# Hybrid decoder trunk on one core: four steps over pairs of blocks become five steps over groups of one, one and two blocks

## What was changed

The groups are now block 0, block 1 and blocks 2 and 3 in the first layer, and two pairs in the second. Each step still reads all 25 weight slots, so five sets of weights are read and not four. The trunk of block 0 runs alone, that of block 1 runs beside the 128 gather slots of block 0, and that of blocks 2 and 3 beside the 128 slots of block 1. The other two trunks run beside 256 slots as before. Where a step's own gathers are more than those of the step before it, VectorE makes three of four V sums in the part of the slots ahead of the route, and not one of two. For a single block the loops over blocks are cut to one, and projections "by feature" move 128 columns and not 256. X comes in by blocks.

```diff
@@ -29,25 +29,35 @@
 W_SLOTS = 25
 W_RING = 3
 
-PAIRS = BLOCKS // 2
-STEPS = DEPTH * PAIRS
-PAIR = 2 * P
-PER_STEP = 2 * SLOTS
-GATHERS = STEPS * PER_STEP
+
+GROUPS = [(0, 0, 1), (0, 1, 1), (0, 2, 2), (1, 0, 2), (1, 2, 2)]
+STEPS = len(GROUPS)
+MOST = 2 * P
+GATHERS = SLOTS * sum(nb for _, _, nb in GROUPS)
+
+START = [SLOTS * sum(nb for _, _, nb in GROUPS[:n]) for n in range(STEPS + 1)]
+STEP_OF = [n for n, (_, _, nb) in enumerate(GROUPS) for _ in range(nb * SLOTS)]
 U_RING, V_RING, DIAG_RING = 6, 6, 5
 LAG = TOPK + 4
 
 DIAG_LEAD, POOL_LAG = 2, 4
 
-TRUNK_AT, ROUTE_AT, DONE_AT = LAG + 2, 146, PER_STEP - 3
+
+def beside(n):
+
+    lo, hi = START[n - 1] + LAG + 2, START[n] - 3
+    return lo, lo + (hi - lo) * 53 // 100, hi
 
 
 def of_vector(t):
 
-    step, slot = divmod(t, PER_STEP)
-    if step == STEPS - 1:
+    n = STEP_OF[min(t + LAG, GATHERS - 1)] + 1
+    if n == STEPS:
         return t % 4 == 3
-    return t % 2 == 1 if TRUNK_AT <= slot + LAG < ROUTE_AT else t % 16 == 15
+    lo, route, _ = beside(n)
+    if not lo <= t + LAG < route:
+        return t % 16 == 15
+    return t % 4 != 0 if START[n + 1] - START[n] > START[n] - START[n - 1] else t % 2 == 1
 
 
 BY_VECTOR = [of_vector(t) for t in range(GATHERS)]
...
-UNITS = ([("f", m) for m in range(8)] + [("z", 0, 0), ("z", 1, 0), ("z", 0, 1), ("z", 1, 1)] + [("f", m) for m in range(8, 12)]
-         + [("sv", 0), ("sv", 1), ("kv", 0), ("kv", 1)] + [("na", 0, 0), ("na", 1, 0), ("na", 0, 1), ("na", 1, 1)])
-UNIT_SLOT = [j // 2 for j in range(24)]
-ATT = 2 * 2 * NSA_H
-
-SLOT_END = ["f1", "f3", "f5", "f7", "z10", "z11", "f9", "f11", "sv1", "kv1", "na10", "na11", "cv", "o01", "o11", "o21", "o31"]
-SLOT_END += [f"q{2 * h + 1}" for h in range(PEER_H)]
-
-
-def phases():
+def units(nb):
+
+    by_block = [b for b in range(nb)]
+    return ([("f", m) for m in range(8)] + [("z", b, i) for i in range(2) for b in by_block] + [("f", m) for m in range(8, 12)]
+            + [("sv", b) for b in by_block] + [("kv", b) for b in by_block] + [("na", b, i) for i in range(2) for b in by_block])
+
+
+def slot_of(what, *at):
+
+    if what == "f":
+        return at[0] // 2 if at[0] < 8 else S_SBQ + (at[0] - 8) // 2
+    return {"z": S_Z, "sv": S_VB, "kv": S_VB + 1, "na": S_NA}[what] + (at[1] if len(at) > 1 else 0)
+
+
+def slot_end(nb):
+
+    b = nb - 1
+    return (["f1", "f3", "f5", "f7", f"z{b}0", f"z{b}1", "f9", "f11", f"sv{b}", f"kv{b}", f"na{b}0", f"na{b}1", "cv"]
+            + [f"o{q}{b}" for q in range(4)] + [f"q{2 * h + 1}" for h in range(PEER_H)])
+
+
+def phases(nb):
...
     middle = [(x, *cost.get(x[0] if x[0] == "u" else x[:2], (0, 0))) for x in order.split()]
+    middle = [m for m in middle if m[0][0] != "u" or int(m[0][1:]) <= len(units(nb))]
...
-    att = [(f"t{k}", 2.5 if k < 8 else 3.5, .7) for k in range(ATT + 5)]
+    att = [(f"t{k}", 2.5 if k < 8 else 3.5, .7) for k in range(8 * nb + 5)]
...
-    return head + middle + cmp_ + att + tail
-
-
-PHASES = phases()
-ORDER = {name: i for i, (name, *_) in enumerate(PHASES)}
-assert len(ORDER) == len(PHASES)
-
-
-def slots():
-
-    work = np.array([max(cost) + .5 for _, *cost in PHASES])
-    at, out = ORDER["r0"], []
-    for part, lo, hi in ((work[:at], TRUNK_AT, ROUTE_AT), (work[at:], ROUTE_AT, DONE_AT)):
+    every = head + middle + cmp_ + att + tail
+    if nb == 2:
+        return every
+    of_block = ("n1t", "n1e", "xt", "xe", "xp", "dl", "cb", "de", "dm", "yp", "ya", "ys", "nt", "ne", "nc", "nd", "ng", "mt", "me", "n2t", "n2e")
+    return [(x, pe / 2, dve / 2) for x, pe, dve in every if not (x[:3] in of_block and x[3:4] == "1" or x[:2] in of_block and x[2:3] == "1")]
+
+
+PHASES = [phases(nb) for _, _, nb in GROUPS]
+ORDER = [{name: i for i, (name, *_) in enumerate(p)} for p in PHASES]
+assert all(len(o) == len(p) for o, p in zip(ORDER, PHASES))
+
+
+def slots(n):
+
+    work = np.array([max(cost) + .5 for _, *cost in PHASES[n]])
+    lo, route, hi = beside(n)
+    at, out = ORDER[n]["r0"], []
+    for part, lo, hi in ((work[:at], lo, route), (work[at:], route, hi)):
         out += list(lo + (np.cumsum(part) - part) / part.sum() * (hi - lo))
     return np.array(out)
 
 
-SLOT_OF = slots()
-
-
-PER = dict(diag1=2, carry=1, conv=8, xbc=8, dtp=1, dt_log=1, dtA=1, acs=1, ed=1, sb_ln=4, softplus=4, x_dt=2, x_dec=2,
-           xskip=2, y=2, diag2=2, diag3=2, sqq=1, rsq=1, sqc=1, rsc=1, roped=1, sgate=1, cmp_z=1, k2=1,
-           cmp_e=1, cmp_p=1, row_max=16, att_o=16, nsa_y=2, diag4=2, rs5=1, diag5=2, top=16,
-           g_sub=1, g_exp=1, gate=1, idx=1, h2=2)
+SLOT_OF = [None] + [slots(n) for n in range(1, STEPS)]
+
+
+PER = dict(carry=1, conv=8, xbc=8, dtp=1, dt_log=1, dtA=1, acs=1, ed=1, sb_ln=4, softplus=4, sqq=1, rsq=1, sqc=1, rsc=1, roped=1, sgate=1,
+           cmp_z=1, k2=1, cmp_e=1, cmp_p=1, rs5=1, top=16, g_sub=1, g_exp=1, gate=1, idx=1)
+PER_BLOCK = dict(diag1=1, x_dt=1, x_dec=1, xskip=1, y=1, diag2=1, diag3=1, diag4=1, diag5=1, row_max=8, att_o=8, nsa_y=1, h2=1)
...
-                    last = T.matmul(out[:, 0:PAIR], cols(i)[:, k, m % 2 * P:(m % 2 + 1) * P], HT[:, k, :], start=(k == 0), stop=(k == KT - 1))
+                    last = T.matmul(out[:, 0:W], cols(i)[:, k, m % 2 * P:(m % 2 + 1) * P], HT[:, k, 0:W], start=(k == 0), stop=(k == KT - 1))
...
+            def cand_at(k):
+
+                h, b = divmod(k - 6, 2)
+                return (h, b) if 0 <= h < PEER_H and b < nb else None
...
-                    m, c = k - 4, k - 6
+                    m, c, d = k - 4, cand_at(k), cand_at(k - 1)
                     if m < 2 * PEER_H:
                         h, half = divmod(m, 2)
                         wait_freed(dve, f"{n}.sc{m}")
-                        for b in range(2):
+                        for b in range(nb):
                             rows.append((sc_s[m % 2][:, b], sc_w[:, b], sv[:, h % 2, half, b], si[:, h % 2, half, b]))
-                    if 0 <= c < 2 * PEER_H:
-                        h, b = divmod(c, 2)
+                    if c:
+                        h, b = c
                         chain(tt(cand.rearrange("p (i j) -> p i j", i=TOPK), over(sv[:, h % 2, 0, b], TOPK),
                                  sv[:, h % 2, 1, b].unsqueeze(1).to_broadcast([P, TOPK, TOPK]), ALU.add))
...
-            sy.dma_start(X[:, 0:2], xb[:, 0:2]).then_inc(sig("x_in0"), 16)
+            sy.dma_start(X[:, 0:1], xb[:, 0:1]).then_inc(sig("x_in0"), 16)
...
-            for n in range(STEPS):
+            for n, (l, f, nb) in enumerate(GROUPS):
...
-                        wait_full(sy, f"{m}.{SLOT_END[j]}")
-                    sy.dma_start(w_ring[:, at_n % W_RING], w_dram[n // PAIRS, i]).then_inc(sig(f"w_in{at_n % W_RING}"), 16)
+                        wait_full(sy, f"{m}.{slot_end(GROUPS[m][2])[j]}")
+                    sy.dma_start(w_ring[:, at_n % W_RING], w_dram[l, i]).then_inc(sig(f"w_in{at_n % W_RING}"), 16)
                     if n == 0 and i == 8:
                         sy.dma_start(n2w_wide[:], param_dram[0, :, few:]).then_inc(sig("n2w_in"), 16)
-                        sy.dma_start(X[:, 2:4], xb[:, 2:4]).then_inc(sig("x_in1"), 16)
+                        for b in range(1, BLOCKS):
+                            sy.dma_start(X[:, b:b + 1], xb[:, b:b + 1]).then_inc(sig(f"x_in{b}"), 16)
             ob = out_dram.rearrange("o (b p) d -> (o p) b d", p=P)
```

More of the change, by code:

```diff
@@ L356, in nth @@
         def nth(n, name, k):
-            return n * PER[name] + k
+            return sum(PER.get(name, 0) + nb * PER_BLOCK.get(name, 0) for _, _, nb in GROUPS[:n]) + k
         class InOrder:
@@ L397, in trunk, with wide, col_of, banked @@
         quarter = [slice(b * 256, (b + 1) * 256) for b in range(4)]
[L399 to L408, removed]
+        def wide(n, kb):
+            _, f, nb = GROUPS[n]
+            return min(nb, f + nb - kb) * P
+        def col_of(n, kb):
+            return kb // 2 * 512 + kb % 2 * GROUPS[n][2] * P
+        def banked(n):
+            _, f, nb = GROUPS[n]
+            return [[(kb, col_of(n, kb) - col_of(n, lo), wide(n, kb)) for kb in range(lo, min(lo + 2, f + nb))] for lo in range(0, f + nb, 2)]
         def before(v):
             return v - VECTOR_SUMS[v], VECTOR_SUMS[v]
+        def tails(n):
+            return sum(f + nb < BLOCKS for _, f, nb in GROUPS[:n + 1])
         def phase_after(n, slot):
-            return int((SLOT_OF <= slot - (n - 1) * PER_STEP).sum()) - 1
+            return int((SLOT_OF[n] <= slot).sum()) - 1
         def tensor_tracks(pe, n):
-            l, p = divmod(n, PAIRS)
-            here = [blk[2 * p + b] for b in range(2)]
+            l, f, nb = GROUPS[n]
+            W = nb * P
             def cols(i):
@@ L464, in head @@
                         pe.wait_ge(sig("consts_in"), 16)
-                        pe.wait_ge(sig("x_in0"), 16)
-                    turned("h", b, X[:, 2 * p + b], lambda k: ("diag1", 0), "n1e")
-                for j, (what, *at_u) in enumerate(UNITS):
```

(43 more changed lines are left out.)

456 lines of the change are left out of this document (233 added, 223 removed).

## What the kernel has to compute

```python
def rms_norm(x, w):
    return x * rsqrt(mean(x * x, -1) + 1e-6) * w

def peer_ffn(h, w_q, sub_keys, u_tab, v_tab):        # h: 512 x 1024
    q = (h @ w_q).reshape(T, 8, 2, 128)              # 8 heads, two halves
    s = einsum('thpd,pkd->thpk', q, sub_keys)        # 128 keys for each half
    sv, si = top_k(s, 16)
    cand = sv[:, :, 0, :, None] + sv[:, :, 1, None, :]
    cv, ci = top_k(cand.reshape(T, 8, 256), 16)
    eidx = si0[ci // 16] * 128 + si1[ci % 16]        # 8 x 16 experts for each token
    g = softmax(cv)
    a = gelu(einsum('thkd,td->thk', u_tab[eidx], h)) # rows of 1024 floats
    return einsum('thk,thkd->td', g * a, v_tab[eidx])

for l in range(2):                                   # x: 512 tokens x 1024, float32
    h = rms_norm(x, norm1_w[l])
    z, xbc, dt, sb_qkv, nsa_q, nsa_kv, nsa_gate = split(h @ w_in[l])
    y_ssd = ssd_mixer(z, xbc, dt, ...)               # causal, state carried over chunks of 128 tokens
    y_sb  = rms_norm(stick_breaking_attention(sb_qkv), sb_out_w[l])        # causal
    y_nsa = rms_norm(nsa_attention(nsa_q, nsa_kv, nsa_gate, ...), nsa_out_w[l])  # causal
    x = x + concatenate([y_ssd, y_sb, y_nsa]) @ w_out[l]
    x = x + peer_ffn(rms_norm(x, norm2_w[l]), peer_w_q[l], sub_keys[l], u_tab[l], v_tab[l])
```

## The kernel as it stood

| | |
|---|---|
| time, median of 3 runs | 3413.87 us (3402.57 to 3432.38) |
| profiled execution | 3414.77 us, span 3413.0 us |
| TensorE (PE) busy | 2684.7 us, 79% |
| VectorE (DVE) busy | 2351.8 us, 69% |
| GpSimd (POOL) busy | 2261.3 us, 66% |
| ScalarE (ACT) busy | 768.8 us, 23% |
| DMA | 1187.53 MB, mean 348 GB/s; rows of U and V 1073.87 MB, the rest 111.72 MB |
| first gather issued | 395.3 us |

### One profiled run, no edit

How to read it: one execution, slowest core, us unless ns; L and a number is a source line. 1 busy time by engine, 2 the same in 40 slices (tenths; PEclk the granted TensorE clock), 3 DMA queues, 4 the chain that set the end, 5 groups by cost and what they waited for, 6 DMA issues and landing times.

```text
span 3413.0 us, 30404 instructions
## 1 busy us (share of the span) xinstructions
PE 2684.7 (79%) x9120; PEld 1566.9 (46%) x9120; DVE 2351.8 (69%) x5335; ACT 768.8 (23%) x1848; POOL 2261.3 (66%) x2059
## 2 busy tenths in 40 slices
PE   8888079898987689888987679988987666667666
PEld 7677057656543246545543247656543222222222
DVE  2327876877689676877699766877688755666564
ACT  2531023442111122332111122433211111111111
POOL 0000276767777776767778776767777777777776
PEclk9879599989999999879999999979999998898889
DMA  5112399989999999989999999989999999999999
GB/s 188 55 50 99 107 376 412 374 314 390 402 372 351 385 410 412 381 315 380 410 403 367 378 395 411 380 315 378 402 383 349 362 410 409 409 409 407 409 409 348
DMA packets 311313, 1187.53 MB, mean 348 GB/s; under 512 B 34544, under 2 KB 34544, under 8 KB 298352
## 3 DMA queue, kind: packets, MB, share of 16 engines
q0 software_dynamic: 294912, 1073.87, 81.7%
q1 hardware_dynamic: 16240, 111.72, 8.4%
HBM read 1183.36 MB, written 2.10 MB: 347 GB/s over the span
## 4 chain that ended last, share of the span: by engine, by line
POOL 31%; PE 29%; DMA 18%; issue 10%; DVE 4%; ACT 1%; ACTq 0%; POOLq 0%; DVEq 0%
DMA v_rows<-expert_v,idx 18%; POOL u_rows L1455 16%; POOL v_rows L1468 15%; PE acc L741 15%; PE bank L448 4%; PE bank L457 4%; PE bank L620 1%; DVE arena L1030 1%; PE bank L670 1%; PE bank L439 1%; PE bank L687 0%; DVE arena L1288 0%; PE bank L671 0%; DVE arena L1280 0%; PE bank L540 0%
## 5 line engine op out<-in xcount | busy, mean ns | idle before, releaser
L741 PE MATMUL acc<-v_rows,diag 128*128 128x512 f32 x2988 | 1555.8, 656 | 616.9 <-DMA v_rows<-expert_v,idx 545.7
L1393 DVE CUSTOM_DVE_ANT_0 u_rows<-u_rows,h 128x1024 f32<-128x1024 f32 x1024 | 1248.4, 1224 | 659.4 <-DMA u_rows<-expert_u,idx 655.6
L1455 POOL DMA_INDIRECT u_rows<-expert_u,idx x1024 | 1119.5, 1093 | 686.4 <-DVE idx L1357 347.0
L1468 POOL DMA_INDIRECT v_rows<-expert_v,idx x1024 | 1138.8, 1112 | 407.5 <-issue 268.6
L741 PEld LDWEIGHTS acc<-v_rows,diag 128*128 128x128 f32 x2988 | 568.4, 206 | 1435.5 <-issue 1190.9
L1021 ACT ACTIVATE diag<-consts,wgt 128x128 f32<-128x128 f32 x747 | 286.6, 397 | 1098.3 <-PE acc L741 884.2
L448 PE MATMUL bank<-HT,w_ring 128*128 128x256 f32 x1792 | 405.8, 381 | 2.1 <-DVE HT L1030 2.1
L1410 DVE SCALAR_TENSOR_TENSOR X<-v_rows,wgt,X 128x1024 f32<-128x1024 f32 x277 | 356.0, 1285 | 53.1 <-DMA v_rows<-expert_v,idx 47.7
L448 PEld LDWEIGHTS bank<-HT,w_ring 128*128 128x128 f32 x1792 | 341.8, 192 | 82.1 <-issue 39.4
L457 PE MATMUL bank<-w_ring,HT 128*128 128x256 f32 (+1 forms) x1280 | 274.7, 372 | 0.0
L457 PEld LDWEIGHTS bank<-w_ring,HT 128*128 128x128 f32 x1280 | 236.6, 191 | 49.8 <-issue 21.2
(11 more groups left out here) (185 smaller groups left out, 1872.9 us busy)
## 6 DMA issues: line engine op xcount, KB each, us to landing
w_ring<-weights SPq DMA_DIRECT2D x100, 1024.0 KB, 8.0
u_rows<-expert_u,idx POOLq DMA_INDIRECT x1024, 7.9
v_rows<-expert_v,idx POOLq DMA_INDIRECT x1024, 7.9
X<-in_x SPq DMA_DIRECT2D x2, 1024.0 KB, 6.6
out<-X SPq DMA_DIRECT2D x4, 512.0 KB, 6.7
n2w_wide<-parameters SPq DMA_DIRECT2D x2, 512.0 KB, 7.9
params<-parameters SPq DMA_DIRECT2D x2, 412.0 KB, 7.7
consts<-constants SPq DMA_DIRECT2D x1, 749.5 KB, 6.4
```

The costliest lines, as they stand in the source:

```text
L741: last = T.matmul(acc[:, at_h], diag[:, i % DIAG_RING], v_rows[:, t % V_RING, at_h], start=(at_t == 0), stop=(t == max(q for q in range(t ...
L1393: made(V.tensor_tensor_reduce(out=rows_u, in0=rows_u, in1=h2[:], scale=1.0, scalar=0.0, op0=ALU.mult, op1=ALU.add, accum_out=dots[:, b % 2 ...
L1455: pool.indirect_dma_start(out=u_rows[:, s % U_RING, :], out_offset=None, in_=u_dram, in_offset=bass.IndirectOffsetOnAxis(ap=idx[:, (n - 1) ...
L1468: pool.indirect_dma_start(out=v_rows[:, t % V_RING, :], out_offset=None, in_=v_dram, in_offset=bass.IndirectOffsetOnAxis(ap=idx[:, t // PE ...
```

## Expected

Bounded by the first two blocks' critical path, with TensorE at a 0.91 busy share beside the trunks and VectorE in the pair's route: 256 + 440 + 540 = 1,236 us against 1,166, 70 us more; forecast 3,475 us, between 3,415 and 3,540.

## On the chip

Change in run time: +2.0%.

The kernel takes 3489.48 us (median of 10 runs, 3465.96 to 3502.05) against 3419.47 us for the kernel before in runs beside it: the ratio is 1.0202, with a 95% interval of 1.017 to 1.0233. It is slower by 70 us. The profiled execution has a span of 3479.5 us against 3413.0 us.

What follows compares the result with a forecast made beforehand.

Steps and rivals of the forecast that it cites:

- three terms: Time until the first two blocks leave the critical path: 256 + 440 + 540 = 1,236 us against 1,166, 70 us more.
- The start of the gathers: Trunk of block 0 alone: 178 us ahead of the route, route about 78; first gather at 256 us, 139 earlier.
- the gathers of block 0: Beside block 1's trunk: 58 us of plain slots, 210 beside trunk and V sums, about 170 of route; 440 us.
- The rest of the program: What follows after the first two blocks leave the critical path at about 1,166 us: the same before and after.
- The gathers of block 1: Beside a pair's trunk: 58 us plain, 251/0.91 = 276 us beside trunk and V sums, 195 of route; 540 us.
- The step that named VectorE's 120 us of search plus its dot products as the limit: Pair's route beside block 1's gathers: VectorE 120 us plus 68 us of dots and sums, 195 us.
- The step by which VectorE's larger share of the V sums was to relieve TensorE: Block 1's gathers, 54 slots: 14 V sums on TensorE beside 222 us of trunk, 251/0.91 = 276 us.
- The way to the other side: TensorE's busy counts overstate occupancy; denser stretches pack to 410 and 490 us, 139 us saved at start, kernel about 3,395 us.

## Looking back

### Why the prediction was right

The prediction said 3,475 us, 70 us slower, from three terms; the kernel is 70 us slower at 3489.48 us. The direction, the size and the main cause held, but the nearly exact sum is luck in part. It had three terms. The start of the gathers was put at 256 us and came at 245.6; the gathers of block 0 were put at 440 and took 407.4; those of block 1 were put at 540 and took 580.4. The misses of 10, 33 and 40 us cancel to 3. The rest of the program, put at no change, became 9 us shorter.

**The main cause.** The trunk of a pair was packed beside 128 gather slots and not 256. With 22 of them ahead of it and the route behind, 54 slots, whose gathers alone would take about 151 us at the 2.8 us a slot of the slots without a trunk, stood beside a piece of trunk that took 300 us or more with any part of the gathers' work thinned. The gathers of block 1 took 580.4 us where they took 379.3 before: 201 us lost, against 150 us won by starting the gathers at 245.6 and not at 395.6 us. Another 24 us were lost beside block 1's own trunk. The rest of the program kept its length (2246 against 2255 us).

**That it is the trunk itself** is shown by taking the gathers' work away, a part at a time. With VectorE's dot products and V sums thinned to 16 columns there, the stretch ahead of the route went from 307 to 300 us, at a clock of 0.90. With 24 MB of weights fewer in the step it went to 301. With 13 V sums moved back to TensorE it stayed at 306. With the V sums on TensorE thinned as well as VectorE's work it took 306, at a clock of 0.80, so what TensorE's own V sums (30 us) are worth at an unchanged clock is not shown. With the whole pair's trunk replaced by that of a single block, in a kernel of eight steps, the gathers of block 1 took 432 us and not 580, and the 54 slots 216 us and not 307. Only work of the trunk moved the stretch by more than 7 us: with its projections cut to an eighth it took 273 us. Within the trunk, two things set the time in turn. For the first 111 us, which hold most of the projections, TensorE is busy for 109 us. For the 196 us after that, which hold the mixers and the output projection, TensorE is busy for 169 us at a mean clock of 0.82, for the most part in small matmuls, and the 27 us between them are waits of at most 8 us each, most of them for VectorE and ScalarE; how much of that part is the clock, how much the chain of small operations and how much the array's work was not taken apart.

**The route** of a pair, 49 slots, took 206 us (the prediction: 195), and there it is VectorE: with the second search of each row left out (three big operations for two small copies), 35 us less of VectorE, it took 175 us in the one run made. The step that named VectorE's 120 us of search plus its dot products as the limit was right.

**The start of the gathers** was put at 256 us, 178 of trunk ahead of the route and 78 of route; it came at 245.6, with 168 and 78. One step of that was wrong. From 32 matmuls that move 128 columns and take 6.68 us, the prediction concluded that a projection by feature costs as much for one block as for two (3.46 us). In the trace of the kernel after, such projections for one block are, from the timeline of TensorE:

```profile
15.73 14.53 PE L487 MATMUL bank<-HT,w_ring 128*128 128x128 f32 x128 [0.83 <-issue]
295.08 5.52 PE L487 MATMUL bank<-HT,w_ring 128*128 128x128 f32 x48
318.44 3.73 PE L487 MATMUL bank<-HT,w_ring 128*128 128x128 f32 x32
```

That is 114 ns a matmul (14.53/128), 1.8 us a unit of 16: half of 3.46. The row that I had used was one of another operation, which begins right after TensorE had waited 5.4 us for ScalarE, in a stretch with a granted clock of 0.66 from 252 to 262 us. In the 6.7 us of the row itself the clock was 0.55, mostly the lower of its two levels (1.2 and not 2.4 GHz); in the 3.46 us row of 256 columns and in the 14.53 us row above it was 1.00. The two prices that looked equal were taken at different clocks, and the row was no price for a run of projections. Ahead of the route a trunk has 12 such units, so the wrong price is worth 20 us (12 x 1.65) there. In the start only 10 us of it show, so something else in that term was too small by 10 us; the record does not say what.

**The gathers of block 0** were put at 440 us, as 58 of plain slots, 210 beside the trunk of block 1 and 170 beside its route, and took 407.4. The plain slots took 41 us: the 58 came from a window of the kernel before (395 to 453 us) that holds 26 slots and not 22, of which the 22 took 45 us there too. The route's slots took 150 us and not 170, a term for which the prediction gives no working. The 210 us came out as 209, but not for the reason given. The prediction had TensorE busy for 196 us and 0.91 of the time; it was busy for 178 us, 0.85 of the time (the trunk of a single block has 120 us of it and not 140, the wrong price above), while the DMA share was 0.96 and TensorE waited 15.8 us there for rows of V to land. With 1/16 of the bytes of weights in that step the stretch took 194 us and the gathers of block 0 took 387.7, close to the 383.1 of the kernel before. So the transfers, the fifth set of weights among them, are in that time, and inside the term a price too high and a share too high cancelled what they took.

**The gathers of block 1** were put at 540 us and took 580.4. Ahead of the route the prediction reckoned 222 us of trunk and 29 of V sums on TensorE, 251 us, divided by a busy share of 0.91, 276 us; it took 307, with TensorE 278.5 us busy. The share was right (0.91), the sum of work 27 us too small, and the term at fault is the trunk's 222 us. It was a difference: 351 us busy in a window of the kernel before, less 129, which is 62 V sums of 2.08 us. That window began at slot 26 and not at slot 22, the first with a piece of the trunk, and the recorded times of trunk and V sums overlap, so a subtraction takes too much away. Counted by themselves, the trunk's matmuls cover 247 us in slots 22 to 145 of the kernel before and the V sums 128, while the two together keep TensorE busy for 360. In the kernel after the trunk's matmuls cover 251 us. With 247 in place of 222 the prediction's own rule gives (247 + 29)/0.91 = 303 us.

The step by which VectorE's larger share of the V sums was to relieve TensorE was worth nothing: with 13 sums moved back TensorE had 26 us more of sums, but its granted clock rose from 0.88 to 0.94, its trunk matmuls got 14 us shorter, and the stretch took 306 us.

**The way to the other side** in the prediction, that the denser stretches pack better than TensorE's busy counts say, did not happen. For the single block its 410 us came out (measured 407.4), but the 54 slots beside the trunk took the 209 us forecast without it, at a lower busy share; the shorter time lies in the plain slots and the route's. For the pair it had 490 us, measured 580.4.

**A step is not free either.** With eight steps of one block, so that no pair is packed into 128 slots, the kernel took 3639.64 us, ratio 1.0653. Blocks 1 and 2 then took 881 us together and not 976, but the gathers of a block with a trunk beside them took 414 to 449 us where the pairs of the kernel before take 379 to 399 a block. With light weights in the second step its gathers took 20 us less, so some 20 us of that are the weights; the rest was not settled. In the first layer's steps of this kernel the DMA share was 0.93 to 0.98.

### What to carry to other kernels

When work runs beside a paced stream, give each piece as much stream as the piece takes by itself: here about 300 us of trunk ahead of the route, which want some 107 slots of 2.8 us, were given 54, and the stream waited for the difference. An earlier start must be paid from somewhere; before moving it, compare what it wins (150 us) with what the shorter stretch behind it can no longer hide (201 us). Take the price of an operation from a long run of that same operation and shape, at the clock that it will have. The work of one kind is better counted by its own operations than as a difference of busy times, in which overlapping records are taken away twice: here the difference was 222 us and the count 247.

### What the runs showed of the hardware

Where TensorE had less work its clock was lower. Ahead of the third step's route (the 54 slots beside the pair's trunk) it was 0.88 in the kernel after, 0.76 with the projections cut to an eighth, and 0.94 with 13 V sums more. With the V sums on it and VectorE's work thinned, the stretch ahead of the route ran at a granted clock of 0.90 and took 300 us; with the V sums thinned too, TensorE lost work, the clock was 0.80 over the stretch and 0.50 for the 92 us from 903 to 995 us, and the stretch took 306 us. In those 92 us TensorE was busy for 85.5 us by the count, in the mixers' many small matmuls, and yet at the lower level. The Trainium skill, page "TensorE: Matmul & The Clock Gate", section "What's actually happening", says that the throttled clock is the default and that activity releases it; these runs agree with that.

The pace of a projection halved with its columns, at a granted clock of 1.00 in both rows: 114 ns a matmul at 128 columns and 216 ns at 256 (3.46/16), although each matmul loads weights of its own, for which the profile shows 192 ns each. The 128 loads from 15 to 30 us cover 14.4 us together, so they overlap one another.
